# Out-projection and first normalisation moved into the feed-forward, with its first two weights streamed

**Trace summary.** The page is one execution under the profiler, slowest core; times in us unless marked ns, Lnnn a source line. Parts: engine busy times, 40 slices in busy tenths (PEclk is TensorE's granted clock), DMA queues, the critical chain, the costliest instruction groups (busy, mean ns, idle before and its releaser), DMA issues.

```text
span 3735.0 us, 74440 instructions; the slowest of 8 cores (3712.6 to 3735.0 us)
## 1 busy us (share of the span) xinstructions
PE 3003.4 (80%) x24952; PEld 1738.7 (47%) x24952; DVE 1988.9 (53%) x3495; ACT 1293.0 (35%) x1992; POOL 501.5 (13%) x436
## 2 busy tenths in 40 slices
PE   0577877777868788888888898864577999999997
PEld 0245555555535555555555555332233444444444
DVE  0245555555657676657666565364632444444444
ACT  0144444444415554444555444142220121111221
POOL 2011111111112110110111110245740000000000
PEclk9798989899979999999999999888888999999999
DMA  9666877577888444455455343769654111101111
GB/s 164 145 129 141 155 146 144 102 146 141 149 175 141 78 90 83 86 121 120 69 89 103 80 81 79 158 160 214 195 144 75 57 57 46 46 29 57 57 46 43
DMA packets 196479, 405.29 MB, mean 109 GB/s; under 512 B 60562, under 2 KB 112018, under 8 KB 190482
## 3 DMA queue, kind: packets, MB, share of 16 engines
q0 software_dynamic: 71808, 195.45, 33.0%
q1 hardware_dynamic: 124308, 205.08, 18.4%
HBM read 502.82 MB, written 93.09 MB: 160 GB/s over the span
## 4 chain that ended last, share of the span: by engine, by line
PE 62%; DMA 11%; issue 10%; DVE 9%; ACT 4%; POOL 2%; another core or an unknown queue 1%; SPq 1%; DVEq 0%; ACTq 0%; POOLq 0%
PE ps_pair L429 31%; PE ps_pair L768 8%; PE ps_pair L627 6%; DMA sb_Xb<-pool,sb_ptT 3%; PE ps_pair L661 3%; PE ps_pair L525 2%; PE ps_pair L549 2%; DMA sb_R<-xp 2%; PE ps_one L686 2%; DVE sb_smx L1365 2%; PE ps_one L565 1%; ACT sb_PTb L978 1%; PE ps_pair L665 1%; DMA mT_d<-sb_mTc 1%
## 5 line engine op out<-in xcount | busy, mean ns | idle before, releaser
L429 PE MATMUL ps_pair<-sb_h2Tb,sb_w_f 128*128 128x512 bf16 (+1 forms) x3168 | 635.6, 364 | 32.3 <-DMA sb_h2Tb<-h2T_d 22.4
L1632 POOL DMA_INDIRECT sb_Xb<-pool,sb_ptT x256 | 243.8, 952 | 1830.0 <-PE ps_pair L525 489.4
L429 PEld LDWEIGHTS ps_pair<-sb_h2Tb,sb_w_f 128*128 128x128 bf16 x3168 | 298.1, 99 | 366.7 <-issue 36.8
L1093 ACT ACTIVATE sb_SIL<-ps_pair 128x512 f32<-128x512 f32 (+1 forms) x198 | 111.0, 561 | 780.4 <-PE ps_pair L429 774.3
L627 PE MATMUL ps_pair<-sb_ident,sb_Xb 128*128 128x128 bf16 x4096 | 288.0, 233 | 115.7 <-DMA sb_Xb<-pool,sb_ptT 59.8
L1283 DVE TENSOR_REDUCE sb_mx<-ps_pair 128x1 f32<-128x512 f32 (+2 forms) x576 | 330.3, 617 | 93.4 <-PE ps_pair L525 60.4
L1004 ACT ACTIVATE sb_Ps<-ps_pair,sb_sm_n 128x1024 bf16<-128x1024 f32 (+1 forms) x136 | 145.4, 1069 | 563.6 <-DVE sb_sm_n L1367 357.1
L768 PE MATMUL ps_pair<-sb_w_f,sb_aT 128*128 128x512 bf16 x1452 | 316.2, 380 | 23.9 <-DMA sb_w_f<-w_ff 23.9
L978 ACT ACTIVATE sb_PTb<-ps_pair 128x1024 bf16<-128x1024 f32 x320 | 286.7, 899 | 139.5 <-PE ps_pair L549 76.3
L627 PEld LDWEIGHTS ps_pair<-sb_ident,sb_Xb 128*128 128x128 bf16 x4096 | 264.1, 105 | 134.7 <-issue 129.7
L1016 ACT COPY sb_XT<-ps_pair 128x1024 bf16<-128x1024 bf16 x256 | 249.4, 1015 | 189.5 <-PE ps_pair L627 155.6
(11 more groups left out here) (210 smaller groups left out, 4236.4 us busy)
## 6 DMA issues: line engine op xcount, KB each, us to landing
sb_w_f<-w_ff POOLq DMA_DIRECT2D x33, 512.0 KB, 41.9
x_d<-sb_R SPq DMA_DIRECT2D x33, 512.0 KB, 2.9
sb_RB<-x_d SPq DMA_DIRECT2D x33, 512.0 KB, 3.7
sb_xr<-xpT SPq DMA_DIRECT2D x64, 256.0 KB
sb_R<-xp SPq DMA_DIRECT2D x32, 512.0 KB, 5.5
yp<-sb_RB SPq DMA_DIRECT2D x32, 512.0 KB, 2.6
sb_wada<-w_ada POOLq DMA_DIRECT2D x24, 512.0 KB, 27.0
h2T_d<-sb_h2T SPq DMA_DIRECT2D x33, 256.0 KB, 4.0
```

The source lines that it names most:

```text
L429: m = h.matmul(o, lhs(kc), rhs(kc), start=kc == 0, stop=kc == KC - 1)
L1632: h.indirect_dma_start(out=Xb[m % NXB][:, :], out_offset=None, in_=pool_d[g][:, :], in_offset=bass.IndirectOffsetOnAxis(ap=ptT[0:NPG, 2 * ...
```

**Starting point.**

| | us |
|---|---|
| time, median of 3 runs | 3802.0 (3754.32 to 3918.69) |
| time of the profiled execution | 3736.55 |
| its span, slowest of 8 cores (3712.6 to 3735.0) | 3735.0 |
| TensorE busy | 3003.4 (80%) |
| VectorE busy | 1988.9 (53%) |
| ScalarE busy | 1293.0 (35%) |
| GpSimd busy | 501.5 (13%) |
| mean DMA traffic | 109 GB/s |

**Computes.**

```python
# one layer; D_MODEL 1024, SEQ 2048, BATCH 16, DEC_BATCH 128 x DEC_SEQ 8, D_FF 2816, 8 heads
def mixer_out(o, conv_y, b_g, g_a, g_c, w_oa, w_oc, w_o):
    y_a = o.reshape(B, T, N_HEADS * V_HEAD) @ w_oa
    y_c = (b_g * conv_y) @ w_oc
    m = jax.nn.sigmoid(g_a) * y_a + jax.nn.sigmoid(g_c) * y_c
    return m @ w_o

def finish(x, mix, ada, ln1_g, ln1_b, w_ff1, w_ff3, w_ff2, ln2_g, ln2_b):
    _, _, g1, sh2, sc2, g2 = ada
    x = layer_norm(ALPHA * x + g1 * mix, ln1_g, ln1_b)
    h2 = x * (1 + sc2) + sh2
    f = (jax.nn.silu(h2 @ w_ff1) * (h2 @ w_ff3)) @ w_ff2
    return layer_norm(ALPHA * x + g2 * f, ln2_g, ln2_b)
```

**Modification.**

- There is no row stage. Four rows of supertile 0 lie between the last prompt merges, and the sample's merges follow at once, with the transpositions of those four rows. In the feed-forward of supertile a, steps 10, 13, 16 and 19 up are each followed by one row of the out-projection of supertile a + 1; its transpositions lie after the tiles down of a.
- h2T is copied from PSUM to the feed-forward's operand in SBUF, and x1 stays in SBUF in eight row buffers R, which replace R and RB. The trips through DRAM (x1_d, h2T_d) are gone. VectorE applies the first LayerNorm's gain and bias to R in even steps 2 to 8 of the supertile's own feed-forward; the last multiplication and addition of the supertile before lie in odd steps 3 to 9.
- w_ff1 and w_ff3 are no longer resident. 22 DMAs from DRAM to DRAM, one behind each of the later page units of the sample, convert them to bf16 in w13_d, 11 groups of 1 MB. SyncE's queue loads group after group into three slots in turn, for each supertile anew; for the last one, five more slots are filled early. w_ff2 stays resident and is loaded when the sample's merges are done.

```diff
-LAG = 4
+NR = 8
+NH2 = 3
+NWR = 3
...
-    H2_LATE = {1 + 2 * i: NROW - LAG + i for i in range(LAG)}
...
+    def row_at(a, c):
+        t = (c - 10) // 3
+        return (a + 1) * TS + t if c >= 10 and c % 3 == 1 and t < TS and (a + 1) * TS + t < NROW else None
+
+    def turned_after(a, t):
+        return [n for n in ((a + 1) * TS + i for i in ((0, 1), (2,), (3,), ())[t]) if n < NROW]
+
+    def w_use(a, g):
+        if a < NS or g < 3:
+            k = NFG * a + g
+            return k % NWR, k // NWR + 1
+        if g < 7 or g == NFG - 1:
+            return NWR + min(g - 3, 4), 1
+        k = NFG * a + g - 4
+        return k % NWR, k // NWR + 1
...
         def ffn_up(a):
             n = 128 * tiles_a(a)
-            h.wait_ge(hb_ld, 16 * (a + 1))
+            for t in range(tiles_a(a)):
+                h.wait_ge(*freed("h2T", a * TS + t))
             for c in range(NFC):
-                if a == 0 and c % 2 == 0:
-                    h.wait_ge(fw_ld[c // 2], 32)
+                i, v = w_use(a, c // 2)
+                if c % 2 == 0:
+                    h.wait_ge(fw_ld[i], 16 * v)
                 o = open2("ff", a, c)
-                for i, w in enumerate(("f1", "f3")):
-                    wt = w_f[w, c // 2]
-                    m = mm(o[:, i * 512:i * 512 + n], lambda kc: wt[:, kc, (c % 2) * 128:(c % 2) * 128 + 128], lambda kc: h2Tb[:, kc, 0:n], 8)
+                for f in range(2):
+                    m = mm(o[:, f * 512:f * 512 + n], lambda kc: w_slot[i][:, f, kc, (c % 2) * 128:(c % 2) * 128 + 128], lambda kc: h2Tb[:, kc, 0:n], 8)
                 filled(m)
-                if a == 0 and c in H2_LATE:
-                    h2_transposes(H2_LATE[c])
+                if row_at(a, c) is not None:
+                    out_row(row_at(a, c))
 
         def ffn_down(a):
             if a == 0:
...
                     for k in range(NFC):
                         if t == 0 and c == 0:
                             h.wait_ge(*freed("ff", a, k))
-                        m = h.matmul(o[:, c * 512:(c + 1) * 512], aT[:, k, t * 128:(t + 1) * 128], w_f2[:, k, c * 512:(c + 1) * 512], start=k == 0, stop=k == NFC - 1)
+                        m = h.matmul(o[:, c * 512:(c + 1) * 512], aT[k][:, t * 128:(t + 1) * 128], w_f2[:, k, c * 512:(c + 1) * 512], start=k == 0, stop=k == NFC - 1)
                 filled(m)
+                for n in turned_after(a, t):
+                    h2_transposes(n)
...
+            if mc >= 4:
+                out_row(mc - 4)
+        for t in range(TS):
+            for mc in (2 * t, 2 * t + 1):
+                for part in range(3):
+                    merge(NS, mc, part)
+            h2_transposes(t)
...
         def h2_out(n):
+            t = n % TS
             h.wait_ge(*full("h2T", n))
-            if n >= 2:
-                h.wait_ge(h2T_st[n % 2], 16 * (n // 2))
-            after()
-            out(h.copy(out=h2T[n % 2][:].rearrange("p k q -> p (k q)"), in_=bank_bf("h2T", n)), "h2T", n)
+            after()
+            out(h.copy(out=h2Tb[:, :, t * 128:(t + 1) * 128], in_=bank_bf("h2T", n).rearrange("p (k q) -> p k q", q=128)), "h2T", n)
+
+        def normalise2(a, t):
+            h.wait_ge(nmr2_rdy, a + 1)
+            after()
+            r = R[(a * TS + t) % NR]
+            up(h.activation(out=r[:], in_=r[:], func=AF.Identity, scale=lrs2[:, t:t + 1], bias=nmr2[:, t:t + 1]), xh2_rdy)
...
-                if c % 2 == 1 and 3 <= c < 3 + 2 * nt:
-                    normalise2(a - 1, (c - 3) // 2)
+                if c % 2 == 0 and 2 <= c < 2 + 2 * nt:
+                    normalise2(a - 1, (c - 2) // 2)
+                if c >= 1 and row_at(a, c - 1) is not None:
+                    deviation(row_at(a, c - 1))
+                if c >= 2 and row_at(a, c - 2) is not None:
+                    normalise(row_at(a, c - 2))
+            if a <= NS:
+                for t in range(tiles_a(a)):
+                    for n in turned_after(a, t):
+                        h2_out(n)
...
+        def row_in(n):
+            a, t = rows_of(n)
+            r = R[n % NR]
+            h.wait_ge(*full("wo", n))
+            if t == 0:
+                h.wait_ge(g1_ld, 16 * (group_a(a) + 1))
+            h.wait_ge(xr_ld[n % NR], 16 * (n // NR + 1))
             after(1)
-            up(h.scalar_tensor_tensor(out=nm_[:, 0:nt], in0=m[:, 0:nt, 0], scalar=-1.0, in1=rs[:, 0:nt], op0=ALU.mult, op1=ALU.mult), s)
+            out(h.scalar_tensor_tensor(out=tmp[:], in0=dbl("wo", n), scalar=0.5, in1=g1bc[:], op0=ALU.mult, op1=ALU.mult), "wo", n)
+            after(1)
+            up(h.scalar_tensor_tensor(out=r[:], in0=r[:], scalar=ALPHA, in1=tmp[:], op0=ALU.mult, op1=ALU.add))
+            stats(r, bst, mv[:, t, :], mv_rdy)
...
+        def residual(n):
+            r = R[n % NR]
+            h.wait_ge(h2_rdy, n + 1)
+            for g, f in ((0, mul), (1, add)):
+                after(1)
+                up(f(r[:], r[:], ln1[:, g, :]))
...
+        def final(n):
+            r = R[n % NR]
+            h.wait_ge(xh2_rdy, n + 1)
+            if n == 0:
+                h.wait_ge(ln2_ld, 32)
+            after()
+            up(mul(r[:], r[:], ln2[0][:]))
             after(1)
-            up(h.scalar_tensor_tensor(out=R[t][:], in0=R[t][:], scalar=ALPHA, in1=tmp[:], op0=ALU.mult, op1=ALU.add))
-            stats(R[t], bst, mv[:, t, :], mv_rdy)
-            for part in parts_after_row(n):
-                merge(*part)
-            row_scale(n)
+            up(add(r[:], r[:], ln2[1][:]), y_rdy)
...
+                    final_scale(a - 1)
+                if c % 2 == 1 and 3 <= c < 3 + 2 * nprev:
+                    final((a - 1) * TS + (c - 3) // 2)
+                if a <= NS and c % 2 == 0 and 2 <= c < 2 + 2 * tiles_a(a):
+                    residual(a * TS + (c - 2) // 2)
+                if c >= 1 and row_at(a, c - 1) is not None:
+                    row_in(row_at(a, c - 1))
+                if c >= 2 and row_at(a, c - 2) is not None:
+                    row_scale(row_at(a, c - 2))
...
+        casts = [(g, i) for g in range(NFG) for i in range(2)]
+
+        def cast():
+            g, i = casts.pop(0)
+            src = wd["w_ff3" if i else "w_ff1"]
+            h.dma_start(out=w13_d[g, :, i], in_=src.rearrange("(k p) n -> p k n", p=128)[:, :, g * 256:(g + 1) * 256]).then_inc(w13_st, 16)
...
+            elif n >= n_first and casts:
+                cast()
...
-            step(h.tensor_tensor(out=ptmp[:], in0=R[t][:], in1=G2[:], op=ALU.mult))
-            if n >= 2:
-                h.wait_ge(*full("h2T", n - 2))
-            step(h.tensor_tensor(out=h2[n % 2][:], in0=ptmp[:], in1=B2[:], op=ALU.add), h2_rdy)
-            if n == 8:
+            step(h.tensor_tensor(out=ptmp[:], in0=R[n % NR][:], in1=G2[:], op=ALU.mult))
+            if n >= NH2:
+                h.wait_ge(*full("h2T", n - NH2))
+            step(h.tensor_tensor(out=h2[n % NH2][:], in0=ptmp[:], in1=B2[:], op=ALU.add), h2_rdy)
+            if n == TS - 1:
                 h.wait_ge(*full("yy", NS, 7))
-                for g in range(NEARLY, NMID):
-                    ff_load(g)
-        h.wait_ge(*full("h2T", NROW - 1))
-        for t in range(TS):
-            h.wait_ge(x1_st[t], 16 * ((NROW - t + TS - 1) // TS))
-        h.wait_ge(h2T_st[0], 16 * ((NROW + 1) // 2))
-        h.wait_ge(h2T_st[1], 16 * (NROW // 2))
-        for g in range(NMID, NFG):
-            ff_load(g)
-        for k in range(11):
-            h.dma_start(out=w_f2[:, 2 * k:2 * k + 2, :], in_=wd["w_ff2"].rearrange("(k p) n -> p k n", p=128)[:, 2 * k:2 * k + 2, :]).then_inc(f2_ld, 16)
+                for k in range(11):
+                    h.dma_start(out=w_f2[:, 2 * k:2 * k + 2, :], in_=wd["w_ff2"].rearrange("(k p) n -> p k n", p=128)[:, 2 * k:2 * k + 2, :]).then_inc(f2_ld, 16)
...
+        def y_store(n):
             a, t = rows_of(n)
-            h.wait_ge(xh_rdy, n + 1)
-            h.dma_start(out=x_rows(x1_d, a, t), in_=R[t][:]).then_inc(x1_st[t], 16)
-
-        def h2T_store(n):
-            a, t = rows_of(n)
-            h.wait_ge(*freed("h2T", n))
-            h.dma_start(out=h2T_d[a, :, :, t * 128:(t + 1) * 128], in_=h2T[n % 2][:]).then_inc(h2T_st[n % 2], 16)
+            h.wait_ge(y_rdy, n + 1)
+            h.dma_start(out=x_rows(yp, a, t) if a < NS else ys, in_=R[n % NR][:]).then_inc(y_st[n % NR], 16)
+
+        def w_load(a, g):
+            i, v = w_use(a, g)
+            h.dma_start(out=w_slot[i][:], in_=w13_d[g]).then_inc(fw_ld[i], 16)
...
+        h.wait_ge(w13_st, 16 * 2 * NFG)
+        for g in range(NWR):
+            w_load(0, g)
...
+            nprev = tiles_a(a - 1) if a else 0
+            new = 0 < a <= NS and group_a(a) != group_a(a - 1)
+            for c in range(NFC):
+                if new and c == 1:
                     h.wait_ge(mv2_rdy, a)
-                h.dma_start(out=g2bc[:], in_=ada_d[group_a(a), :, 3 * D:4 * D]).then_inc(g2_ld, 16)
-        h.wait_ge(y_st[0], 16 * (NS + 1))
-        for t in range(1, TS):
```

(200 more changed lines are left out.)

107 lines of the change are left out of this document (15 added, 92 removed).

**After the run.** Run time went down by 3.2%.

The changed kernel took 3629.03 us, median of 4 runs (3627.59 to 3901.3), against 3778.16 us before (3742.64 to 3918.69). Some executions of either kernel are lengthened by a lower clock on one die; ratios and comparisons here leave them out. The ratio is 0.968, with a 95% interval from 0.9644 to 0.9716: 3.2% faster. The two profiled executions took 3736.55 us and 3629.11 us, and 3595 us had been predicted, with a range from 3530 to 3680.

A forecast was written before the change was run, and what follows sets the result against it. Feed-forward bound by TensorE, row stage by DMA and chain waits; 346 us removed less 167 kept, some 180, less 20, 10 and 20 given back, plus 20 gained: net 150, so 3737 becomes about 3585; predicted 3595, range 3530 to 3680.

The forecast's parts named there:

- The row stage is not bound by TensorE, and its idle time goes: Row stage before the feed-forward, 2446.1 to 2768.9 us: in one 40 us stretch TensorE is busy only 16 us.
- DMA at its limit holds the rows: Row stage: in one 40 us stretch DMA is at its limit and the chain waits 14.6 us for one row of x.
- 346 us removed: Before the feed-forward: the row stage, 322.8 us, and the 23.4 us wait for w_ff2 go, 346 us together.
- What TensorE keeps: Row-stage work added to the feed-forward: 33 rows 115 us, 264 transpositions 22, sample's merges about 30; 167 us in all.
- Waits at the new seams between rows and feed-forward, 20 us: Feed-forward with rows woven in: waits for PSUM banks and for operands at the new seams give back 20 us.
- VectorE's load: First half up: VectorE's two products and four tile passes need some 7 us in two steps of 6.9 us; just fits.
- The load of w_ff2 beside the stream of w_ff1 and w_ff3, 20 us: The load of w_ff2, now beside the weight stream, gives back about 20 us.
- The stream fits beside the feed-forward: Feed-forward weights: 1 MB in 6.9 us, 152 GB/s, fits within about 340 GB/s if DMA is fully used.
- The conversions among the page gathers, 10 us: Page gathers: the weight conversions placed among them give back 10 us.
- 20 us gained ahead of the row stage: Before the row stage: loads and stores no longer compete with the feed-forward's weights, 20 us gained.

**Why the prediction was right, and where its sum was off.**

The main cause is shown: the changed kernel is faster because the chain of each row of the out-projection (VectorE, ScalarE, GpSimd, and transposition) now runs while TensorE does feed-forward. With the rows taken out of the feed-forward steps again and set in blocks between the supertiles, with all transfers and buffers as in the changed kernel, the time was 3817.1 us, 1.021 of the kernel before, against 3629.0 us and 0.968.

- **The row stage is not bound by TensorE, and its idle time goes.** Right. From the last operation of attention to the feed-forward's first matmul it was 373.9 us before and is 107.1 us after. The last 22.4 us before the feed-forward were not the chain of the rows: TensorE waited for the first supertile's h2T, whose load is issued on SyncE's queue only at 2730.2 us, behind the store of the last row but one, and with the stores cut the wait was still 21.7 us. Issuing that load earlier may have saved some of this without the change; no run tried it.
- **DMA at its limit holds the rows.** This half of the reason was too large. In the kernel before, with the stores of x1 and h2T cut to one partition, the time fell by only 24 to 27 us, to 3703.8 and 3706.7 us. With the loads of w_ff1 and w_ff3 put off as well, the rows still came 6.91 us apart for 3.9 us of TensorE work, at a DMA share of 0.38, and the later rows of the kernel before have the same pace at 0.68. From row 11 to row 32 these two cuts together saved 30 of 191.0 us. The chain of one row set most of the pace, and traffic only some rows of it.
- **346 us removed.** This is the step that was off. The stage was taken to end at 2768.9 us, where the long run of feed-forward matmuls begins in the chain that ended last. But the first feed-forward matmul stands at 2736.3 us: eight steps of the first supertile (128 matmuls x 0.216 = 27.6 us) and the transpositions of four rows lie before 2768.9, and the changed kernel has to do them too. The stage was 290.2 us from 2446.1. Without that slip the net is about 122 us instead of 150, so the sum's 3585 us becomes about 3613 and the forecast of 3595 about 3623, against 3629 measured.
- **What TensorE keeps.** Right for the rows, too large for the rest: 115 us had been set for 33 rows, and they take 33 x 3.45 = 114; the transpositions were set at 22 us and take 15 (264 at 0.056); the sample's merges were set at 30 and take about 20 (2457.8 to 2479.5, with the transpositions of four rows in them).
- **Waits at the new seams between rows and feed-forward, 20 us.** Too small. Waits for aT went from 9.9 to 37.4 us, and the clock after them cost 6.8 us: 34 us more than before. VectorE's load, which the forecast had weighed and found to fit, does not make them. ScalarE's order does: silu stands in its queue behind the square root of a row whose statistics aren't ready. With the square root one step later the kernel took 3586.8 us, 0.959, and TensorE was busy for 134.00 of 134.00 us in a supertile. Moving the rows one step earlier instead changed nothing (0.9677), as the same order stood there.
- **The load of w_ff2 beside the stream of w_ff1 and w_ff3, 20 us.** Right in size: one wait of 20.3 us, the fourth group of weights, which took from 2488.1 to 2521.7 us to land where the median load takes 5.9 us. In that stretch the packets of SyncE's queue take 59.2% and those of GpSimd's, which loads w_ff2, 44.6% of the 16 DMA engines' time. The Trainium skill, DMA: Bandwidth & Descriptors, "Issuing engines are not separate DMA queues", says that DMAs of all engines run on the same 16 and interleave, which agrees with this. That w_ff2 alone makes the wait is not shown: three loads of 0.5 MB stood ahead in SyncE's own queue (g2bc and the second LayerNorm's gain and bias) and took 25.6 to 30.7 us to land.
- **The stream fits beside the feed-forward.** Right: 94 loads of 1 MB, one wait. The feed-forward's traffic rose from 47 to about 126 GB/s, at a DMA share of 0.36 where it was 0.14.
- **The conversions among the page gathers, 10 us.** Smaller: the page phase took 2116.0 us after and 2114.2 us before on the two profiled cores, and 2106.8 and 2102.7 us in the mean of all eight.
- **20 us gained ahead of the row stage.** Smaller. From attention's last operation to the first sample merge it is 81.5 us with one row before (2362.4 to 2443.8), 85.4 us with four rows after; without the rows 78.0 and 71.6, so 6 us.

Between the two profiled executions 107 us were gained, where 150 had been forecast. The slip of 28 us and the 14 us by which the seams were too small make up the difference. The smaller terms cancel, which is luck: 14 us less were gained ahead of the stage and the start-up came out some 8 us longer on the second core, while the kept work was 18 us and the conversions 8 us less than set.

**What to carry to other kernels.**

A stage whose engines hand one row on to each other can be held by the chain of a row and not by its traffic (here 6.91 us a row at a DMA share of 0.68 and of 0.38); put it under a stage that keeps TensorE busy, and cost it by the instructions that TensorE keeps. When one stage's end is read from a chain, look for the next stage's first instruction in the timeline, since the two may overlap already. When work is woven into another engine's loop, look at the in-order queues of the engines beside it: an operation that waits for a late operand belongs one step later, behind the work that the bottleneck waits for.

**What was not expected of the hardware.**

VectorE's smallest operations can last nearly as long as one of GpSimd's. In the run with the rows in blocks, VectorE's operation on one element a partition takes 0.16 us or 2.17 us, and the long one ends when GpSimd's ends (2631.28 and 2631.27 us):

```profile
2623.71 0.16 DVE L1549 SCALAR_TENSOR_TENSOR sb_nmr<-sb_mv,sb_lrs 128x1 f32<-128x1 f32 x1
...
2628.93 2.34 POOL L1724 TENSOR_TENSOR sb_h<-sb_ptmp,sb_B 128x1024 bf16<-128x1024 f32 x1 [0.20 <-POOL sb_ptmp L1721]
2629.11 2.17 DVE L1549 SCALAR_TENSOR_TENSOR sb_nmr<-sb_mv,sb_lrs 128x1 f32<-128x1 f32 x1
```

The Trainium skill, SBUF — State Buffer, "Terms", has this under "shared port pair": VectorE and GpSimd arbitrate for it, and the loser waits for the whole instruction. The rows agree. In the row stage of the kernel before it is part of a row's 6.91 us: the update of R there takes 2.08 us on average (2446 to 2769 us), and 1.23 us at its shortest.

```profile
L1531 DVE SCALAR_TENSOR_TENSOR sb_R<-sb_R,sb_tmp 128x1024 f32<-128x1024 f32 x32 | 66.4, 2075 | 3.3
```
